# bf16 copies of the weights, kept in DRAM by the sample phase and read by the prompt phase

## The chip, the cores and the metric

One Trainium2 chip with 8 cores. Each core takes one prompt sequence of 2048 tokens and 16 of the 128 sample sequences; the weights are the same on every core. The metric is the device time of the slowest core, in microseconds, over a whole execution.

## What is computed

One layer of a hybrid decoder, for two groups of requests that share the weights:

```python
h   = rmsnorm(x, norm1_w) * (1 + sc1) + sh1
qkv, gdn_gate, beta_raw, a_raw, sq, sk, sv, ga, gb = split(h @ w_in)     # w_in: 1024 x 7696
o_a = gated_delta_rule(silu(causal_dwconv4(qkv)), beta, g)               # 8 heads, 128 x 128 state
y_a = gated_rmsnorm(o_a, gdn_gate) @ w_gdn_out
y_b = sliding_window_sink_attention(sq, sk, sv) @ w_swa_out              # window 128
x   = x + gt1 * ((sigmoid(ga) * y_a + sigmoid(gb) * y_b) @ w_o)
h2  = rmsnorm(x, norm2_w) * (1 + sc2) + sh2
gc  = causal_dwconv3(h2 @ w_ffn_gate) + ffn_conv_b                       # 1024 x 2816
x   = x + gt2 * ((silu(gc) * (h2 @ w_ffn_up)) @ w_ffn_down)
y   = rmsnorm(x, final_norm_w)
```

The prompt starts from empty states; the sample group has one token for each sequence, carried states of the delta rule (st_S), the convolutions, and caches of keys and values (st_k, st_v). All states are returned as well.

## The kernel before

**Weights.** They lie in DRAM as float32 and are used as bf16. Each load is a DMA issued by GpSimd (queue `pool`) that casts on the way into an SBUF tile [128, 8, 512] in bf16: 1024 KB, read as eight rows of 2 KB for each partition. The tiles form a ring: `nextw()` (L409) takes the next of the list `wlist['cur']`. Three tiles, `W8_0` to `W8_2` (L404), are always in it; in the second part of the sample phase two more are carved out of the arena, in the third part one, and in the merge and FFN stretches of a prompt block four (`FW`). `wload` (L415) issues a load. After the constants are built, GpSimd does nothing else: `pool_to` (L383) sends the compute operations written for it to VectorE.

**Order.** Every engine runs its instructions in the order in which the program writes them. `K.op` and `K.dma` (L113, L128) put a wait in front of an instruction for each object it reads or writes, from what `_deps` (L86) finds in `Tile.lw`, the last write, and `Tile.rd`, the reads since. A DMA counts on the semaphore of one object, its `semtile`. So a load into a tile waits for the last reader of this tile, and a second load into the same tile waits until the first has landed. `switch` (L169) makes the arena's tiles of one phase wait for those of another.

**Phases.** Modulation vectors from w_mod (12 loads). Then `sample_phase()` (L612), for 16 tokens, so that each weight tile is used in 8 or 32 short matmuls. Its first part loads q, k, v, gate and beta columns of w_in (9 loads, L710 to L717, ring of 3), then runs the delta rule over st_S with loads and stores on SP's queue. The second part loads the attention columns (3 loads, ring of 5), copies st_k and st_v through SBUF (L832 to L838) and attends. The third (L906 to L961, ring of 4) loads the branch gates, the three square matrices, gate, up and down: 28 loads. Then four prompt blocks of 512 tokens (L974): RMSNorm, a 16-column load, eight heads of the delta rule with four loads of 128 columns into one tile (L1026, L1027), attention, the merge with four loads of 128 columns into one tile for each of 8 steps (L1375 to L1378), w_o, gate and up by 256 columns (L1407), down (L1433). Each block loads all of these weights anew.

Of the kernel before, what the change touches and what calls it, by code (L numbers as in the profile page):

```python
# [8 lines left out]
BF16 = mybir.dt.bfloat16  # L9
# [263 lines left out]
def build_nc(debug=False, nblk=NBLK, do_sample=True, stop=None):  # L273
    nc = bass.Bass("TRN2", target_bir_lowering=False)

    def din(name, shape):
        return nc.dram_tensor(name, list(shape), F32, kind="ExternalInput").ap()
# [16 lines left out]
    w_in = din("w_in", [D, INW])  # L294
# [4 lines left out]
    w_gdn_out = din("w_gdn_out", [D, D])  # L299
    swa_sinks = din("swa_sinks", [16])  # L300
    w_swa_out = din("w_swa_out", [D, D])
    w_o = din("w_o", [D, D])
    w_ffn_gate = din("w_ffn_gate", [D, DFF])
    w_ffn_up = din("w_ffn_up", [D, DFF])
    ffn_conv_w = din("ffn_conv_w", [3, DFF])
    ffn_conv_b = din("ffn_conv_b", [1, DFF])
    w_ffn_down = din("w_ffn_down", [DFF, D])
# [15 lines left out]
    with ExitStack() as es:  # L323
        k = K(nc, es)
# [17 lines left out]
        try:  # L342
# [66 lines left out]
            def nextw():  # L409
                wl = wlist['cur']  # L410
                t_ = wl[ring['w8'] % len(wl)]
                ring['w8'] += 1
                return t_

            def wload(src, ncols, c0=0, tile=None):  # L415
                if tile is None:
                    tile = nextw()
                k.dma('pool', tile[:, :, c0:c0 + ncols], src.rearrange("(c p) n -> p c n", p=128), writes=[tile])
                return tile

            with ExitStack() as es2:
# [47 lines left out]
                for half in range(2):  # L469
                    b = k.bank()  # L470
                    for g in range(6):
                        wt = wload(w_mod[:, (half * 6 + g) * 512:(half * 6 + g + 1) * 512], 512)
                        for j in range(4):
                            jj = g * 4 + j
                            for kk in range(8):
                                k.mm(b[:, jj * 17:(jj + 1) * 17], wt[:, kk, j * 128:(j + 1) * 128], scT[:, kk, :], [wt, scT], [b],
                                     start=(kk == 0), stop=(kk == 7))
                    k.tt(modT[:, half * 24:(half + 1) * 24, :], b[:, 0:24 * 17].rearrange("p (c r) -> p c r", r=17),
                         bc(bmT[:, half * 24:(half + 1) * 24], 2, 17), ALU.add, [b, bmT], [modT])
                    k.rel(b)  # L480
# [131 lines left out]
            def sample_phase():  # L612
# [97 lines left out]
                for g_ in range(6):  # L710
                    wt = wload(w_in[:, OFF_QKV + g_ * 512:OFF_QKV + (g_ + 1) * 512], 512)
                    tok_mm(hTs, wt, 0, 512, qkv_p[g_ // 2][0:NS, (g_ % 2) * 512:(g_ % 2 + 1) * 512], qkv_p[g_ // 2])
                for g_ in range(2):
                    wt = wload(w_in[:, OFF_GATE + g_ * 512:OFF_GATE + (g_ + 1) * 512], 512)
                    tok_mm(hTs, wt, 0, 512, gate_s[0:NS, g_ * 512:(g_ + 1) * 512], gate_s, func=AF.Silu)
                wt = wload(w_in[:, OFF_BETA:OFF_BETA + 16], 16)
# [103 lines left out]
                for i_ in range(3):  # L820
                    try:
                        W2x.append(c2("W2x%d" % i_, [128, 8, 512], BF16))
                    except AssertionError:
                        break
                k.switch('S1', 'S2')
                wlist['cur'] = W8 + W2x
                for g_ in range(2):
                    wt = wload(w_in[:, OFF_SQ + g_ * 512:OFF_SQ + (g_ + 1) * 512], 512)
                    tok_mm(hTs, wt, 0, 512, q_s[:, g_ * 512:(g_ + 1) * 512], q_s, scale=0.125)
                wt = wload(w_in[:, OFF_SK:OFF_SK + 512], 512)  # L830
# [19 lines left out]
                for a_ in range(2):  # L850
                    k.tr(b[:, a_ * 128:(a_ + 1) * 128], scT[:, a_ * 8:(a_ + 1) * 8, :].rearrange("p s h -> p (s h)"), identf[:], [scT, identf], [b])
                k.op('dve', lambda e: e.tensor_reduce(out=mx_s[:], in_=b[:, 0:256].rearrange("p (a q) -> p a q", q=128), axis=AX.X, op=ALU.max),
                     reads=[b], writes=[mx_s])
# [45 lines left out]
                for i_ in range(3):  # L899
                    try:  # L900
                        W3x.append(c3("W3x%d" % i_, [128, 8, 512], BF16))
                    except AssertionError:
                        break
                k.switch('S2', 'S3')
                wlist['cur'] = W8 + W3x
                for g_ in range(4):  # L906
                    wt = wload(w_in[:, OFF_GA + g_ * 512:OFF_GA + (g_ + 1) * 512], 512)
                    tok_mm(hTs, wt, 0, 512, gab[:, g_ * 512:(g_ + 1) * 512], gab, func=AF.Sigmoid)
                for g_ in range(2):
                    wt = wload(w_gdn_out[:, g_ * 512:(g_ + 1) * 512], 512)  # L910
                    tok_mm(onTs, wt, 0, 512, yab[:, g_ * 512:(g_ + 1) * 512], yab)
                for g_ in range(2):
                    wt = wload(w_swa_out[:, g_ * 512:(g_ + 1) * 512], 512)
# [5 lines left out]
                for g_ in range(2):  # L919
                    wt = wload(w_o[:, g_ * 512:(g_ + 1) * 512], 512)  # L920
# [8 lines left out]
                for (wsrc, dstT, is_gate) in ((w_ffn_gate, gT, True), (w_ffn_up, uT, False)):  # L929
                    for g_ in range(6):  # L930
                        n = 512 if g_ < 5 else DFF - 5 * 512
                        wt = wload(wsrc[:, g_ * 512:g_ * 512 + n], n)
# [17 lines left out]
                for hf in range(2):  # L950
                    b = k.bank()
                    for kg in range(3):
                        nk = 8 if kg < 2 else NFC - 16
                        wt = nextw()
                        k.dma('pool', wt[:, 0:nk, :], w_ffn_down[kg * 1024:kg * 1024 + nk * 128, hf * 512:(hf + 1) * 512].rearrange("(c p) n -> p c n", p=128),
                              writes=[wt])
                        for kk in range(nk):
                            kf = kg * 8 + kk
                            k.mm(b[0:NS, :], aTs[:, kf, :], wt[:, kk, :], [aTs, wt], [b], start=(kf == 0), stop=(kf == NFC - 1))
                    k.tt(mix_s[:, hf * 512:(hf + 1) * 512], b[0:NS, :], gtok2[0:NS, hf * 512:(hf + 1) * 512], ALU.mult, [b, gtok2], [mix_s])  # L960
                    k.rel(b)  # L961
# [3 lines left out]
                k.act(rs1[0:NS, :], rs1[0:NS, :], AF.Exp, [rs1], [rs1], scale=-0.5)  # L965
                k.stt(ys[:], xs_3[:], rs1[0:NS, :], fnw_bc[0:NS, :], ALU.mult, ALU.mult, [xs_3, rs1, fnw_bc], [ys])
                k.dma('sp', y_s, ys[:], reads=[ys])
                k.switch('S3', 'G')
                wlist['cur'] = W8

            if do_sample:
                sample_phase()

            for blk in range(nblk):  # L974
                t0 = blk * TB
# [13 lines left out]
                wt = wload(w_in[:, OFF_BETA:OFF_BETA + 16], 16)  # L989
# [264 lines left out]
                wt = wload(w_in[:, OFF_SK:OFF_SK + 512], 512)  # L1254
# [32 lines left out]
                for half in range(2):  # L1287
                    wt = wload(w_in[:, OFF_SQ + half * 512:OFF_SQ + (half + 1) * 512], 512)
# [84 lines left out]
                for j in range(8):  # L1373
                    wt = nextw()
# [30 lines left out]
                for jp in range(NFC // 2):  # L1405
                    wt = nextw()
# [21 lines left out]
                for hf in range(2):  # L1428
                    bs = [k.bank() for _ in range(4)]
                    for kg in range(3):  # L1430
                        nk = 8 if kg < 2 else NFC - 16
                        wt = nextw()
                        k.dma('pool', wt[:, 0:nk, :], w_ffn_down[kg * 1024:kg * 1024 + nk * 128, hf * 512:(hf + 1) * 512].rearrange("(c p) n -> p c n", p=128),  # L1433
                              writes=[wt])
                        for kk in range(nk):
                            kf = kg * 8 + kk
                            for t in range(4):
                                k.mm(bs[t][:, :], actT[:, kf, t * 128:(t + 1) * 128], wt[:, kk, :], [actT, wt], [bs[t]], start=(kf == 0), stop=(kf == NFC - 1))
                    for t in range(4):
                        k.tt(sga[:], bs[t][:, :], g2bc[:, hf * 512:(hf + 1) * 512], ALU.mult, [bs[t], g2bc], [sga])  # L1440
                        k.tt(x1[t][:, hf * 512:(hf + 1) * 512], x1[t][:, hf * 512:(hf + 1) * 512], sga[:], ALU.add, [x1[t], sga], [x1[t]], eng='pool')
                    k.rel(*bs)
# [70 lines left out]
```

How the kernel before makes its waits and increments, by code:

```python
    def _deps(self, e, reads, writes):  # L86
        deps = {}
        def add(kv):
            k_, v = kv
            if deps.get(k_, 0) < v:
                deps[k_] = v
        for t in reads:
            if t.lw:
                add(t.lw)
            if getattr(t, 'excl', False):
                for kv in t.rd.items():
                    if kv[0] != e:
                        add(kv)
        for t in writes:
            if t.lw:
                add(t.lw)
            for kv in t.rd.items():
                add(kv)
        for k_, v in deps.items():
            if k_ == e and e == 'pe':
                continue
            if self.seen[e].get(k_, 0) >= v:
                continue
            self.eng[e].wait_ge(self.sem[k_], v)
            self.seen[e][k_] = v
# [1 line left out]
    def op(self, e, fn, reads=(), writes=()):  # L113
# [2 lines left out]
        self._deps(e, reads, writes)  # L116
        ins = fn(self.eng[e])
        ins.then_inc(self.sem[e], 1)
        self.cnt[e] += 1
# [60 lines left out]
    def barrier(self):  # L180
        for e in self.eng:
            for T in self.tiles:
                if T.dkey is not None and self.seen[e].get(T.dkey, 0) < T.dcnt:
                    self.eng[e].wait_ge(self.sem[T.dkey], T.dcnt)
                    self.seen[e][T.dkey] = T.dcnt
            for k_ in self.eng:
                if k_ != e and self.cnt[k_] > 0 and self.seen[e].get(k_, 0) < self.cnt[k_]:
                    self.eng[e].wait_ge(self.sem[k_], self.cnt[k_])
                    self.seen[e][k_] = self.cnt[k_]
```

## Time and profile before

| | us |
|---|---|
| median of 2 runs | 5885.04 (5884.02 to 5886.05) |
| the profiled execution | 5915.62 |
| span of its slowest core (core 5) | 5914.6 |
| spans of all cores | 5863.3 to 5914.6 |
| busy: TensorE / VectorE / ScalarE / GpSimd | 3115.8 / 2573.0 / 1405.6 / 397.2 |

The rows are of core 5 in the profiled execution; their times count from the span's start. The sample phase ends at about 1000 us, and the four prompt blocks take the rest. GpSimd's busy time is almost only that of issuing DMAs. A DMA share is that of the core's 16 DMA engines, and it can go above 1 where packets overlap. Line numbers are mostly those of helpers: L135 is every DMA, L210 every matmul, L221 every transpose, L234 every tensor_tensor; what tells the place is the tile or tensor named, and the time.

### The profile page before, as it was taken

What the parts mean: (1) busy time and instruction counts of PE and PEld (TensorE: products, weight loads), DVE (VectorE), ACT (ScalarE), POOL (GpSimd) and SP (SyncE); (2) the same over time, 40 slices, a digit from 0 to 9 for tenths busy, and PEclk for the clock granted to TensorE, in tenths of its full rate; (3) what the DMA queues carried; (4) which work ended last, traced back from release to release, by engine and by line L of the source; (5) the groups of instructions that cost most, each with busy time, mean ns of one, the idle gap of its engine ahead of it and who ended that gap; (6) DMA issues with size and microseconds to landing.
All of it is one profiled execution on the core that took longest, in us unless ns stands there. A gap on an engine that the chain in (4) does not pass through costs nothing.

```text
span 5914.6 us, 54545 instructions; the slowest of 8 cores (5863.3 to 5914.6 us)
## 1 busy us (share of the span) xinstructions
PE 3115.8 (53%) x16013; PEld 1651.9 (28%) x16013; DVE 2573.0 (44%) x5382; ACT 1405.6 (24%) x3147; POOL 397.2 (7%) x470
## 2 busy tenths in 40 slices
PE   2542153556652754655536735565357355565386
PEld 2110011333322322333323323333233133333232
DVE  1341131555544343555543435555434255554434
ACT  0000001222223313222233132222233222222421
POOL 1000001000001110000011000000111000000110
PEclk9755576555565885555568955555667655555578
DMA  8633149211014752011055531100447311116465
GB/s 110 113 92 67 44 63 138 22 15 15 8 17 41 88 81 34 8 15 15 9 49 65 75 57 15 15 9 14 38 49 103 49 17 15 15 15 15 41 86 67
DMA packets 540671, 266.84 MB, mean 45 GB/s; under 512 B 292463, under 2 KB 535904, under 8 KB 540227
## 3 DMA queue, kind: packets, MB, share of 16 engines
q0 software_dynamic: 459200, 209.38, 30.6%
q1 hardware_dynamic: 81180, 53.96, 4.2%
q8 instruction: 136, 2.23, 0.2%
q14 instruction: 155, 1.27, 0.1%
HBM read 449.80 MB, written 22.83 MB: 80 GB/s over the span
## 4 chain that ended last, share of the span: by engine, by line
PE 43%; DVE 25%; ACT 11%; issue 9%; DMA 7%; SPq 3%; DVEq 1%; ACTq 0%; another core or an unknown queue 0%; POOL 0%; POOLq 0%
PE psum L210 40%; DVE arena L234 14%; ACT arena L231 6%; DVE arena L244 5%; SPq L135 3%; PE psum L221 3%; ACT arena L250 3%; DVE arena L252 1%; DMA arena<-st_S 1%; DVE arena L1314 1%; ACT hT L231 1%; DMA W<-w_mod 1%; DVEq L110 1%; DVE arena L238 1%; DMA arena<-w_ffn_down 1%
## 5 line engine op out<-in xcount | busy, mean ns | idle before, releaser
L210 PE MATMUL psum<-arena 64*64 64x128 bf16 (+9 forms) x7174 | 1115.7, 314 | 489.7 <-DVE arena L234 328.3
L210 PEld LDWEIGHTS psum<-arena 64*64 64x64 bf16 (+6 forms) x7174 | 768.5, 170 | 894.4 <-issue 774.3
L250 ACT ACTIVATE arena<-psum 64x256 bf16<-64x256 f32 (+4 forms) x984 | 448.6, 475 | 1399.0 <-PE psum L210 1019.6
L234 DVE TENSOR_TENSOR arena<-psum,arena 64x256 bf16<-64x256 f32 (+8 forms) x1032 | 507.8, 527 | 481.3 <-PE psum L210 241.0
L234 DVE TENSOR_TENSOR arena<-arena 128x1024 f32<-128x1024 f32 (+11 forms) x445 | 373.8, 843 | 479.3 <-ACT arena L231 270.2
L210 PE MATMUL psum<-hT,W 128*128 128x512 bf16 x2080 | 555.4, 431 | 27.2 <-DVE arena L252 18.0
L221 PE MATMUL psum<-identb,arena 128*128 128x128 bf16 (+2 forms) x1344 | 151.0, 291 | 676.8 <-DVE arena L234 647.2
L231 ACT ACTIVATE arena<-arena 128x256 bf16<-128x256 f32 (+7 forms) x533 | 294.7, 553 | 624.9 <-DVE arena L234 306.2
L234 DVE TENSOR_TENSOR arena<-arena,psum 64x128 f32<-64x128 f32 (+4 forms) x696 | 267.1, 384 | 365.7 <-PE psum L210 271.6
L135 POOL DMA_DIRECT2D W<-w_in x186 | 163.2, 878 | 3259.3 <-PE psum L210 2774.1
L221 PEld LDWEIGHTS psum<-identb,arena 128*128 128x128 bf16 (+2 forms) x1344 | 121.4, 146 | 761.7 <-issue 761.7
L210 PEld LDWEIGHTS psum<-hT,W 128*128 128x128 bf16 x2080 | 218.8, 108 | 334.9 <-issue 186.8
L210 PE MATMUL psum<-hT,arena 128*128 128x512 bf16 x1120 | 274.3, 406 | 34.7 <-DVE arena L252 24.3
L210 PE MATMUL psum<-arena,Esel 16*128 16x512 f32 (+1 forms) x160 | 121.5, 929 | 268.3 <-DVE arena L234 268.3
L231 ACT ACTIVATE arena<-psum 128x512 f32<-128x512 f32 (+3 forms) x170 | 99.4, 586 | 579.2 <-PE psum L210 412.6
L244 DVE SCALAR_TENSOR_TENSOR arena<-arena,cwT 128x512 f32<-128x512 f32 x288 | 216.3, 751 | 30.7 <-DVE arena L244 0.9
L231 ACT ACTIVATE arena<-psum,arena 64x128 f32<-64x128 f32 (+1 forms) x258 | 92.3, 358 | 549.2 <-DVE arena L238 276.7
L210 PE MATMUL psum<-arena,onesb 128*128 128x512 bf16 x64 | 37.4, 584 | 332.3 <-DVE arena L234 332.3
L221 PE MATMUL psum<-identb,xn 128*128 128x128 bf16 (+1 forms) x272 | 31.9, 290 | 319.2 <-DVE xn L238 300.9
L231 ACT ACT_TABLE_LOAD x89 | 114.2, 1283 | 301.6 <-PE psum L210 171.3
L210 PE MATMUL psum<-arena,Um 64*64 64x512 f32 (+1 forms) x72 | 63.7, 986 | 196.6 <-DVE arena L234 196.6
L210 PEld LDWEIGHTS psum<-hT,arena 128*128 128x128 bf16 x1120 | 113.7, 103 | 190.3 <-issue 114.5
(215 smaller groups left out, 3260.7 us busy)
## 6 DMA issues: line engine op xcount, KB each, us to landing
W<-w_in POOLq DMA_DIRECT2D x156, 256.0 KB, 4.3
W<-w_in POOLq DMA_DIRECT2D x25, 1024.0 KB, 9.8
arena<-st_S SPq DMA_DIRECT2D x32, 512.0 KB, 5.2
arena<-w_ffn_gate POOLq DMA_DIRECT2D x27, 512.0 KB, 8.3
arena<-w_ffn_up POOLq DMA_DIRECT2D x26, 512.0 KB, 6.3
W<-w_mod POOLq DMA_DIRECT2D x12, 1024.0 KB, 18.1
W<-w_ffn_down POOLq DMA_DIRECT2D x10, 1024.0 KB, 15.3
arena<-w_ffn_down POOLq DMA_DIRECT2D x10, 1024.0 KB, 13.1
```

The source lines that it names most:

```text
L110: self.eng[e].wait_ge(self.sem[k_], v)
L135: self.eng[q].dma_start(out=out, in_=in_, **kw).then_inc(self.sem[T.dkey], 16)
L210: self.op('pe', lambda e: e.matmul(out, lhsT=lhsT, rhs=rhs, start=start, stop=stop), reads=r, writes=w)
L221: self.op('pe', lambda e: e.transpose(out=out, in_=in_, identity=ident), reads=r, writes=w)
L231: self.op('act', lambda e: e.activation(out=out, in_=in_, func=func, **kw), reads=r, writes=w)
L234: self.op(eng, lambda e: e.tensor_tensor(out=out, in0=in0, in1=in1, op=op), reads=r, writes=w)
L238: self.op(eng, lambda e: e.tensor_scalar(out=out, in0=in0, scalar1=s1, scalar2=None, op0=op0), reads=r, writes=w)
L244: self.op('dve', lambda e: e.scalar_tensor_tensor(out=out, in0=in0, scalar=scalar, in1=in1, op0=op0, op1=op1), reads=r, writes=w)
L250: self.op('act', lambda e: e.activation(out=out, in_=in_, func=AF.Copy), reads=r, writes=w)
L252: self.op(eng, lambda e: e.tensor_copy(out=out, in_=in_), reads=r, writes=w)
L1314: k.op('dve', lambda e: e.tensor_reduce(out=mx[:], in_=sc[:], axis=AX.X, op=ALU.max), reads=[sc], writes=[mx])
```

## The change

In the sample phase each load of a weight matrix other than w_mod is followed by a store: the bf16 tile goes from SBUF to a DRAM tensor of the same shape (`w_in_bf` and six more), with rows of 1 KB. In the prompt phase the same slices are read from there, as bf16, by the same queue into the same tiles. The stores are issued by GpSimd, each two loads late (`flush_stores(2)`), and the rest at the ends of the three parts. One `Tile` stands for each DRAM tensor, so a store waits, on GpSimd, for the landing of its load and of the store before it to the same tensor, and a load into an SBUF tile waits for the store that reads this tile. A prompt load waits for the last store to its tensor; it counts on the SBUF tile's semaphore (`semtile`). Number and shape of the prompt's loads stay, and so do the engines' other instructions.

```diff
--- before.py
+++ after.py
@@ -412,10 +412,40 @@
                 ring['w8'] += 1
                 return t_
 
+            WCACHE = {}
+            if do_sample:
+                for nm_, ap_ in (("w_in", w_in), ("w_gdn_out", w_gdn_out), ("w_swa_out", w_swa_out), ("w_o", w_o),
+                                 ("w_ffn_gate", w_ffn_gate), ("w_ffn_up", w_ffn_up), ("w_ffn_down", w_ffn_down)):
+                    h_ = nc.dram_tensor(nm_ + "_bf", list(ap_.shape), BF16)
+                    tk_ = Tile(None, nm_ + "_bf")
+                    k.tiles.append(tk_)
+                    WCACHE[ap_.tensor.name] = (h_, tk_)
+            wmode = {'m': 'plain', 'pend': []}
+
+            def cache_ap(src):
+                h_, tk_ = WCACHE[src.tensor.name]
+                return bass.AP(h_, src.offset, [list(x_) for x_ in src.ap]), tk_
+
+            def flush_stores(keep):
+                while len(wmode['pend']) > keep:
+                    (dst_, tk_, tile_, tap_) = wmode['pend'].pop(0)
+                    k.dma('pool', dst_, tap_, reads=[tile_], writes=[tk_])
+
+            def wdma(tile, tile_ap, src2d):
+                if wmode['m'] == 'prompt' and src2d.tensor.name in WCACHE:
+                    csrc, tk_ = cache_ap(src2d)
+                    k.dma('pool', tile_ap, csrc.rearrange("(c p) n -> p c n", p=128), reads=[tk_], writes=[tile], semtile=tile)
+                    return
+                k.dma('pool', tile_ap, src2d.rearrange("(c p) n -> p c n", p=128), writes=[tile])
+                if wmode['m'] == 'sample' and src2d.tensor.name in WCACHE:
+                    cdst, tk_ = cache_ap(src2d)
+                    wmode['pend'].append((cdst.rearrange("(c p) n -> p c n", p=128), tk_, tile, tile_ap))
+                    flush_stores(2)
+
             def wload(src, ncols, c0=0, tile=None):
                 if tile is None:
                     tile = nextw()
-                k.dma('pool', tile[:, :, c0:c0 + ncols], src.rearrange("(c p) n -> p c n", p=128), writes=[tile])
+                wdma(tile, tile[:, :, c0:c0 + ncols], src)
                 return tile
 
             with ExitStack() as es2:
@@ -822,6 +852,7 @@
                         W2x.append(c2("W2x%d" % i_, [128, 8, 512], BF16))
                     except AssertionError:
                         break
+                flush_stores(0)
                 k.switch('S1', 'S2')
                 wlist['cur'] = W8 + W2x
                 for g_ in range(2):
@@ -901,6 +932,7 @@
                         W3x.append(c3("W3x%d" % i_, [128, 8, 512], BF16))
                     except AssertionError:
                         break
+                flush_stores(0)
                 k.switch('S2', 'S3')
                 wlist['cur'] = W8 + W3x
                 for g_ in range(4):
@@ -952,8 +984,7 @@
                     for kg in range(3):
                         nk = 8 if kg < 2 else NFC - 16
                         wt = nextw()
-                        k.dma('pool', wt[:, 0:nk, :], w_ffn_down[kg * 1024:kg * 1024 + nk * 128, hf * 512:(hf + 1) * 512].rearrange("(c p) n -> p c n", p=128),
-                              writes=[wt])
+                        wdma(wt, wt[:, 0:nk, :], w_ffn_down[kg * 1024:kg * 1024 + nk * 128, hf * 512:(hf + 1) * 512])
                         for kk in range(nk):
                             kf = kg * 8 + kk
                             k.mm(b[0:NS, :], aTs[:, kf, :], wt[:, kk, :], [aTs, wt], [b], start=(kf == 0), stop=(kf == NFC - 1))
@@ -965,11 +996,15 @@
                 k.act(rs1[0:NS, :], rs1[0:NS, :], AF.Exp, [rs1], [rs1], scale=-0.5)
                 k.stt(ys[:], xs_3[:], rs1[0:NS, :], fnw_bc[0:NS, :], ALU.mult, ALU.mult, [xs_3, rs1, fnw_bc], [ys])
                 k.dma('sp', y_s, ys[:], reads=[ys])
+                flush_stores(0)
                 k.switch('S3', 'G')
                 wlist['cur'] = W8
 
             if do_sample:
+                wmode['m'] = 'sample'
                 sample_phase()
+                flush_stores(0)
+                wmode['m'] = 'prompt'
 
             for blk in range(nblk):
                 t0 = blk * TB
@@ -1430,8 +1465,7 @@
                     for kg in range(3):
                         nk = 8 if kg < 2 else NFC - 16
                         wt = nextw()
-                        k.dma('pool', wt[:, 0:nk, :], w_ffn_down[kg * 1024:kg * 1024 + nk * 128, hf * 512:(hf + 1) * 512].rearrange("(c p) n -> p c n", p=128),
-                              writes=[wt])
+                        wdma(wt, wt[:, 0:nk, :], w_ffn_down[kg * 1024:kg * 1024 + nk * 128, hf * 512:(hf + 1) * 512])
                         for kk in range(nk):
                             kf = kg * 8 + kk
                             for t in range(4):
```

## Rows read from the trace of the kernel before

**Rows 1.** The page: queue, memory, chain, and one row of DMA issues.

```profile
q0 software_dynamic: 459200, 209.38, 30.6%
...
HBM read 449.80 MB, written 22.83 MB: 80 GB/s over the span
...
PE 43%; DVE 25%; ACT 11%; issue 9%; DMA 7%; SPq 3%; DVEq 1%; ACTq 0%; another core or an unknown queue 0%; POOL 0%; POOLq 0%
...
W<-w_in POOLq DMA_DIRECT2D x25, 1024.0 KB, 9.8
```

**Rows 2.** Waits of TensorE, 1000 to 5915 us: total, times, longest; first and last.

```profile
PE psum L210 <- DVE arena L234: 926.8, 322, 18.1
...
PE psum L210 <- issue: 0.3, 2, 0.2
```

**Rows 3.** Waits of all engines, the same stretch, same columns.

```profile
POOL W L135 <- DMA W<-w_in: 521.7, 123, 7.6
...
ACT arena L231 <- DMA y_p<-arena: 65.0, 12, 8.2
...
ACT xn L231 <- DMA xres<-x_p: 26.2, 4, 7.0
```

**Rows 4.** Busy time by stretch, then granted clock, DMA share, GB/s.

```profile
828.00:998.00 170.00, 70.71 (x557) 30.67 (x555) 25.46 (x45) 10.98 (x16) 24.38 (x28) 0.63 1.09 152
1000.00:1880.00 880.00, 457.51 (x2596) 274.51 (x2596) 446.44 (x1006) 253.04 (x584) 53.69 (x61) 0.57 0.22 24
1880.00:2035.00 155.00, 91.73 (x464) 45.95 (x464) 55.63 (x104) 55.35 (x129) 16.60 (x19) 0.80 0.48 61
2035.00:2160.00 125.00, 92.47 (x396) 38.97 (x397) 63.67 (x131) 28.36 (x45) 13.92 (x16) 0.90 0.67 90
2214.00:3446.00 1232.00, 673.36 (x3596) 374.47 (x3596) 583.81 (x1262) 348.87 (x785) 85.78 (x98) 0.64 0.30 38
```

**Rows 5.** Waits of TensorE, 828 to 1000 us.

```profile
PE psum L210 <- DMA W<-w_ffn_up: 26.4, 5, 6.8
```

**Rows 6.** DMA view, 828 to 1000 us; GB/s in 40 equal slices.

```profile
GB/s 114 156 158 167 152 177 151 153 176 152 151 178 171 154 151 196 195 58 139 132 168 146 159 190 146 155 163 162 147 165 158 158 158 134 160 200 205 71 61 43
...
q0 software_dynamic: 28282, 25.12, 107.2%
...
arena<-w_ffn_down POOLq DMA_DIRECT2D x1, 768.0 KB, 18.4
```

**Rows 7.** DMA view, 712 to 790 us.

```profile
q1 hardware_dynamic: 4136, 4.19, 15.1%
```

**Rows 8.** Timeline of GpSimd, start and duration, loads of both sample ends.

```profile
167.40 0.89 POOL L135 DMA_DIRECT2D W<-w_in  x1 [38.68 <-PE psum L210]
...
972.99 0.82 POOL L135 DMA_DIRECT2D arena<-w_ffn_down  x1 [2.97 <-PE psum L210]
```

**Rows 9.** Timeline of TensorE: tiles of the first part, st_S loop, head 0.

```profile
180.75 3.26 PE L210 MATMUL psum<-W,hTs 128*16 128x512 bf16 x8 [10.77 <-DMA W<-w_in]
...
208.74 3.76 PE L210 MATMUL psum<-W,hTs 128*16 128x512 bf16 x16 [3.14 <-DMA W<-w_in]
...
245.17 3.87 PE L210 MATMUL psum<-arena,OH 128*16 128x512 f32 x8 [0.62 <-DVE arena L234]
...
1046.62 3.60 PE L210 MATMUL psum<-hT,W 128*128 128x512 bf16 x8
```

**Rows 10.** DMA view, 1160 to 1660 us.

```profile
W<-w_in POOLq DMA_DIRECT2D x3, 1024.0 KB, 8.6
```

**Rows 11.** Pieces of the chain in order of time, start and duration.

```profile
482.76 110.75 SPq L135
...
599.10 80.40 SPq L135
```

**Rows 12.** DMA view, 595 to 685 us.

```profile
GB/s 24 24 28 24 24 24 24 24 25 24 24 24 24 24 24 24 25 24 24 24 24 24 24 24 25 24 24 24 24 24 24 24 25 24 24 24 24 25 24 19
...
q1 hardware_dynamic: 2146, 2.16, 6.8%
```

## The prediction

> **What bounds the kernel now.** I read the page's queues and its chain first [rows 1]. The software queue of GpSimd moves 209.38 MB as written, the HBM is read for 449.80 MB: the weights lie in HBM as float32 and are cast on the way, so a 1024 KB tile costs 2.10 MB of HBM reads. The chain that ended last has 7% DMA. The question is where this 7% lies.
>
> The waits of TensorE, split at 1000 us, answer it [rows 2]. After 1000 us, in the four prompt blocks, what TensorE waits for is VectorE and ScalarE; no DMA is among its waits, for any weight. The waits for DMA that other engines have there are GpSimd's own (it spaces its loads), 65.0 us for y_p and 26.2 us for x_p [rows 3]. Weight loads run far ahead of use: the ring of tiles covers them. The table by stage says the same [rows 4]: the merge and FFN stretches of a block have DMA shares of 0.48 and 0.67, the GDN stretch 0.22. In the sample phase it is otherwise: its last stretch, 828 to 998 us, has DMA share 1.09 at 152 GB/s [rows 4], and TensorE waits there for tile after tile of weights, 26.4 us for w_ffn_up alone [rows 5]. So the sample phase is the place that waits for weight DMAs, and the prompt phase is not.
>
> **What it removes.** In the prompt each weight DMA reads half the bytes. Its issue stays one instruction of 0.9 us [rows 8], its packets keep their number and their size at the SBUF end, and the four loads into one tile still wait for each other. Since no compute instruction waits for a weight there, I cost the saving at 0: it is hidden behind the VectorE, TensorE and ScalarE chain, some 1230 us a block [rows 4]. If that cover were gone, the price would be GpSimd's own spacing; it is not gone. At most the y_p and x_p waits could shrink, 91 us in all [rows 3]; these are bounds, and mostly fixed latency of short transfers. I take 0, with 0 to 30 us of gain for the range (a third of 91).
>
> **What it adds.** One store for each sample-phase load, on the same queue: 9 loads of the first part (8 tiles of 1024 KB and one of 32 KB), 3 in the second, 28 in the third. With a tile at 1024 KB, the third part's first three (of w_in) are issued early, at 483 us, and what is loaded after 828 us is 23.5 tiles: w_in 1, the three square matrices 6, gate and up 11, down 5.5. A store waits for the landing of its load and, because the cache of one tensor is one object for the tracker, for the landing of the store before it. The next load into that SBUF tile waits for the store.
>
> Price of a store. The nearest row is o_k_s and o_v_s: SBUF to HBM in the same 1 KB packets, on SP's queue: 4136 packets, 15.1% of 16 engines in 78 us [rows 7], so 15.1% x 78 x 16 / 4136 = 45.6 ns a packet, and 1024 packets over 16 engines 2.9 us. While loads keep the queue full there is a second bound, the HBM: 25.12 MB were written by the queue in 172 us [rows 6]; 24 tiles, of which 23.5 landed from 828.2 to 991.4 us, 6.94 us each, and a tile reads 2.10 MB. A store adds 1.05 MB, so half of it, 3.5 us. I take 3.5, since loads reach 200 and 205 GB/s in a few 4.3 us slices of this stretch and average 151 [rows 6], which looks like cores sharing a limit. Bounds: 1.4 us (if loads could run at the 205 GB/s of the best slices, 5.1 us a tile, 5.1 + 2.9 = 8.0 against 6.9, rounded up), and 6.9 (a store as dear as a load).
>
> The Trainium skill, HBM Reference, section Access, says that two cores of a pair get about 358 GB/s each when both stream. By that figure a load with its store (3.15 MB) would take an estimated 8.8 us where I take 10.4, and the third part would lose some 42 us where I say 80. The trace shows the loads alone at 2 x 151 = 302 GB/s of reads, below the page's figure, so I keep the row.
>
> *First part, 126 to 212 us.* It has a ring of 3 tiles. Loads 0 to 2 land before x_s is normalised and cost nothing more. Load 3 is issued at 167.40, when TensorE frees its tile, load 7 is used at 208.74 [rows 8, 9]; now the tiles come 7.0 us apart, (208.74 - 180.75) / 4, with three in flight. After the change load i+3 waits for store i; that store was issued behind loads i+1 and i+2, so the queue is empty when load i+3 starts, and only one load and one store are ever in flight. A 1024 KB load alone lands 8.6 us after issue [rows 10]. With its store (3.5) and a wake-up (0.3) that is 12.4 us a tile. Load 3 lands at 167.4 + 8.6 = 176, load 7 at 176 + 4 x 12.4 = 225.6, the store that frees the 16-column tile at 229.5, that load at 233 (32 KB, 3.2 us). The beta matmul, which ends at 212.5 now, ends at 234.5: **+22 us**. All that follows waits on it, since TensorE's order is fixed. Bounds +10 (store at 1.4, load at 7.0) and +40 (store at 6.9, load at 9.8, the median of all [rows 1]). The leftover stores and two query loads then fall into the first st_S loop, whose 512 KB loads just keep up with 4.5 us (3.87 + 0.62) an iteration [rows 9]: **+3**.
>
> *Second part, 483 to 828 us.* st_k and st_v have 127 partitions and go through one of the 16 engines: their 4.2 MB take 483 to 685 us, SP's issue stands 110.75 and 80.40 us on the chain [rows 11], and that engine runs at 24 GB/s, 6.8% of sixteen, without a gap [rows 12]. Weight tiles spread over 16 engines, so each tile stored in this time takes 64 packets of that engine. Stores of w_in's SQ0, SQ1, SK and GA0 fall here: 4 x 64 x 45.6 ns = **+12 us** (bounds 8 and 16). The other 15 engines are idle and cost nothing.
>
> *Third part, 828 to 991 us.* The ring has 4 tiles, so a load can stand behind each store, and the queue stays full: the price is throughput. Stores issued ahead of the last load's end: those of 22.75 tiles. 22.75 x 3.5 = **+80 us** (32 to 157).
>
> *The handover.* The last stores land some 14 us after the last down load; the prompt's first tiles then come 4 x 5 us later. The last down load is issued at 972.99 and lands 18.4 us later, at 991.4 [rows 6, 8]; head 0's matmul starts at 1046.62, 55 us after it [rows 9], and needs about 34: 0, with 21 us to spare. The four x_p loads are on SP and wait for none of it.
>
> **Sum.** 22 + 3 + 12 + 80 = +117 us on an execution of 5915.6 us (span 5914.6, slowest core), 1.97%. The median of the runs is 5885.04, 0.5% below the profiled one; scaled, 5885 + 116 = 6001 us.
>
> **Rivals.**
> *Headroom.* Stores use the other direction of the links and cost 1.4 us each. For it: 205 GB/s slices, and q0's share above 100%, packets overlapping. Against it: 151 on average. Third part +32, the rest 10 + 8: +50, 5935 us; with 2.9 us a store, +100, 5985.
> *A serial chain in the third part too.* A store waits for the one before it, and if landing in HBM under load takes longer than the load beside it covers, each tile takes the 12.4 us of the first part: 22.75 x (12.4 - 6.94) = 124, with the rest 161: 6045 us. The point from which it decides is a landing delay beyond about 5 us (a load's time in the queue) after a store's last packet.
> The Trainium skill, DMA: Bandwidth & Descriptors, section on the anatomy of one DMA on the SWDGE path, says that most of the fixed 2.0 us is the write's receipt and that HBM is the heaviest target. It speaks for this rival; no store from GpSimd stands in this trace.
> *Not slower.* The prompt gains: with half the reads, x_p and y_p and the loads of the neighbour core land sooner. One mechanism, in the prompt's SP transfers; it decides if it gives back more than 116 us. All it has there is 91 us of waits, and no weight wait. Even all of it with the main sum leaves +26, 5911 us; only together with headroom does it reach 5844.
> *The handover bites.* If the flush holds GpSimd for more than 35 us where I say 14, block 0's first head starts late, us for us: at 65 us it costs 30 more, 6031.
> *The change does not do what it says*, so prompt loads still read float32: excluded by the source tensor's type.
>
> **How the numbers follow.** Forecast 0.43; headroom 0.25; serial chain 0.20; not slower 0.05; handover 0.07. The range, 8 in 10, reaches down to 5940, near headroom's low end, and up to 6095: third part at 6.9 us a store (157), first part 35, second 16, the loop 3, +211. A measurement of this kernel tells about 2%, 118 us, from no change. The forecast stands at this boundary: of its 0.43 half is slower, with all of serial chain and handover, and nothing of headroom. Slower 0.49, same 0.47, faster 0.04.
>
> **What the profile after would show.** Right: TensorE's waits for DMA after 1000 us (shifted) still absent; HBM reads down by some 150 MB, written up by 39 MB; tiles 12 us apart in the first part and 10.4 in the third; the st_k, st_v stretch 12 us longer; the prompt blocks each as long as before. Wrong: a prompt block shorter by over 8 us; 8 us a tile in the third part (headroom), or over 12 (chain); TensorE waiting for w_in at the start of block 0 (handover).

## The result and the profile after

| | before | after |
|---|---|---|
| median, us | 5888.50 (10 runs) | 6038.54 (11 runs) |
| profiled execution, us | 5915.62 | 6012.43 |
| core 3 in it, span | 5870.6 | 6011.4 |

The ratio is 1.0235, with a 95% interval of 1.0198 to 1.0272: slower by some 138 us. The interval reaches just below 2%, so that the loss is at least 2% is likely and not certain. In some executions the cores of one die show a lower granted clock than the others and take longer; the ratio leaves the slowest of these out (the medians of the table lie 150 us apart), and in the profiled execution of before cores 4 to 7 stand at 0.637 against 0.649 and 31 us longer. The rows ahead of the prediction are of one of these, core 5. So the stages are compared here on the same core of both, core 3, and as medians over cores; against core 5 the loss would look like 97 us only.

The page after, the same lines as [rows 1]: q0's packets, MB and share, the HBM, the chain.

```profile
q0 software_dynamic: 108560, 248.74, 18.1%
...
HBM read 292.38 MB, written 62.19 MB: 59 GB/s over the span
...
PE 40%; DVE 26%; ACT 11%; DMA 10%; issue 9%; SPq 4%; DVEq 1%; ACTq 0%; another core or an unknown queue 0%; POOL 0%; POOLq 0%
```

These rows are of core 3, the slowest after, and [rows 1] of core 5, the slowest before. The HBM is read for 157 MB less and written for 39 MB more. Yet the chain now has 10% DMA where it had 7%. The packets of q0 fell from 459200 to 108560, which I had not forecast; more on it below.

**The prompt phase gained nothing.** Waits of TensorE from 1135 us on (engine, releaser: total us, times, longest), the answer to [rows 2]:

```profile
PE psum L210 <- DVE arena L234: 922.2, 320, 18.1
PE psum L221 <- DVE arena L234: 646.1, 96, 10.0
...
PE psum L210 <- issue: 0.5, 3, 0.2
```

No DMA is in the list, and VectorE's entries are the old ones (926.8 us for the first before, 647.2 for the second). The waits for DMA of the other engines in the same stretch, as [rows 3]:

```profile
POOL W L135 <- DMA W<-w_in_bf: 438.3, 124, 9.9
...
ACT arena L231 <- DMA y_p<-arena: 57.2, 12, 5.7
...
ACT xn L231 <- DMA xres<-x_p: 31.4, 4, 9.4
```

GpSimd waits less for the w_in loads into W, 438.3 us for 521.7; y_p and x_p together stand at 88.6 us for 91.2. Busy time by stretch of block 0, shifted by the sample phase's delay, with the granted clock, DMA share and GB/s at the end of each line, as in [rows 4]:

```profile
1135.00:2010.00 875.00, 459.95 (x2596) 275.38 (x2596) 444.02 (x1000) 250.03 (x575) 55.03 (x62) 0.57 0.09 25
2010.00:2165.00 155.00, 91.47 (x460) 45.75 (x461) 57.88 (x110) 53.98 (x130) 15.51 (x18) 0.79 0.21 58
2165.00:2290.00 125.00, 87.61 (x380) 36.86 (x378) 64.14 (x131) 31.95 (x53) 14.31 (x17) 0.88 0.32 93
```

The DMA shares are less than half of before (0.09, 0.21, 0.32 for 0.22, 0.48, 0.67), and for all that the phase is not shorter. From the first beta matmul of block 0 to the end, core 3 takes 4839.9 us, and 4839.4 before.

**The sample phase by parts.** Each part's end is an instruction of the timelines: the beta matmul's end (first part), the issue of the load that waits for the last o_S_s (the two loops over st_S), the issue of the first load after the attention (second part), the last down matmul (third part), the first beta matmul of block 0 (handover). Medians over the 8 cores, us:

| | before | after | difference | predicted |
|---|---|---|---|---|
| first part, from 0 | 210.8 | 246.0 | +35 | +22 |
| loops over st_S | 267.1 | 269.0 | +2 | +3 |
| second part | 342.5 | 353.6 | +11 | +12 |
| third part | 164.2 | 251.9 | +88 | +80 |
| handover | 44.7 | 47.9 | +3 | 0 |
| sum | | | +139 | +117 |

The first part on GpSimd of core 3 (start, duration; the idle time before and its releaser in brackets): a load and the store two loads behind it go out together, and then GpSimd waits for that store.

```profile
167.98 0.88 POOL L135 DMA_DIRECT2D W<-w_in  x1 [28.57 <-PE psum L210]
168.85 0.90 POOL L135 DMA_DIRECT2D w_in_bf<-W  x1
183.95 0.87 POOL L135 DMA_DIRECT2D W<-w_in  x1 [14.21 <-PE psum L210]
184.81 0.90 POOL L135 DMA_DIRECT2D w_in_bf<-W  x1
198.80 0.87 POOL L135 DMA_DIRECT2D W<-w_in  x1 [13.10 <-DMA w_in_bf<-W]
```

TensorE in the same part: one weight tile each, and the wait for the load. In [rows 9] these lines stood 7.0 us apart.

```profile
180.64 3.57 PE L210 MATMUL psum<-W,hTs 128*16 128x512 bf16 x8 [9.24 <-DMA W<-w_in]
195.03 3.57 PE L210 MATMUL psum<-W,hTs 128*16 128x512 bf16 x8 [10.82 <-DMA W<-w_in]
208.69 3.57 PE L210 MATMUL psum<-W,hTs 128*16 128x512 bf16 x8 [10.09 <-DMA W<-w_in]
225.71 3.57 PE L210 MATMUL psum<-W,hTs 128*16 128x512 bf16 x8 [13.44 <-DMA W<-w_in]
239.30 3.57 PE L210 MATMUL psum<-W,hTs 128*16 128x512 bf16 x8 [10.02 <-DMA W<-w_in]
246.12 0.34 PE L210 MATMUL psum<-W,hTs 128*16 128x16 bf16 x8 [3.25 <-DMA W<-w_in]
```

They are 14.7 us apart, (239.30 - 180.64) / 4. The third part, core 3, 872 to 1124 us, q0's packets, MB and share as in [rows 6]:

```profile
DMA packets 32074, 50.22 MB, mean 199 GB/s; under 512 B 848, under 2 KB 25936, under 8 KB 32016
...
q0 software_dynamic: 31968, 49.55, 103.2%
```

49.55 MB instead of 25.12 pass with the engines as full as before (103.2%). Of the MB, 24.6 are loads, which read twice as much from the HBM, and 24.9 are stores: 2 x 24.6 + 24.9 = 74 MB through the HBM in 252 us, 294 GB/s, where it was 302 GB/s in [rows 6]. The second part and the handover, pieces of the chain of core 3 (start, us), the first of the kernel before and the others of the changed one:

```profile
480.54 107.12 SPq L135
...
515.32 121.45 SPq L135
...
642.41 80.35 SPq L135
...
1130.83 7.43 DMA xres<-x_p
```

The first of SP's two long issues [rows 11] takes 121.45 us for 107.12 on the same core (110.75 on core 5). Four stores are issued beside it, at 516.34 to 563.78 us. The second, with none beside it, takes 80.35 us, as before. The last line is the first x_p load, issued while the last stores are still under way: 7.43 us, for 3.97 before on core 3 (4.02 on core 5).

### The profile page after: what moved, and what is told of

It reads as the page before. It is cut to its first block, busy times and chain, and to the rows that moved or that the text cites. A ratio compares the mean times of both kernels' runs of the same rounds, so it can differ in the third digit from the quotient of the medians.

```text
span 6011.4 us, 54638 instructions; the slowest of 8 cores (6001.4 to 6011.4 us)
## 1 busy us (share of the span) xinstructions
PE 3083.6 (51%) x16013; PEld 1639.5 (27%) x16013; DVE 2573.7 (43%) x5382; ACT 1402.0 (23%) x3147; POOL 435.5 (7%) x510
## 3 DMA queue, kind: packets, MB, share of 16 engines
q0 software_dynamic: 108560, 248.74, 18.1%
## 4 chain that ended last, share of the span: by engine, by line
PE 40%; DVE 26%; ACT 11%; DMA 10%; issue 9%; SPq 4%; DVEq 1%; ACTq 0%; another core or an unknown queue 0%; POOL 0%; POOLq 0%
PE psum L210 37%; DVE arena L234 13%; ACT arena L231 6%; DVE arena L244 5%; SPq L135 4%; ACT arena L250 3%; PE psum L221 3%; DMA w_in_bf<-W 2%; DVE arena L252 1%; DMA arena<-st_S 1%; DVE arena L1349 1%; ACT hT L231 1%; DMA W<-w_mod 1%; DVEq L110 1%; DMA w_ffn_up_bf<-W 1%
## 5 line engine op out<-in xcount | busy, mean ns | idle before, releaser
L210 PE MATMUL psum<-hT,W 128*128 128x512 bf16 x2080 | 540.6, 422 | 33.2 <-DVE arena L252 23.8
L135 POOL DMA_DIRECT2D W<-w_in_bf x172 | 152.2, 885 | 3173.6 <-PE psum L210 2782.4
L210 PE MATMUL psum<-hT,arena 128*128 128x512 bf16 x1120 | 257.1, 386 | 44.5 <-DVE arena L252 35.2
## 6 DMA issues: line engine op xcount, KB each, us to landing
w_in_bf<-W POOLq DMA_DIRECT2D x13, 1024.0 KB, 13.5
```

The source lines that it names most:

```text
L135: self.eng[q].dma_start(out=out, in_=in_, **kw).then_inc(self.sem[T.dkey], 16)
L210: self.op('pe', lambda e: e.matmul(out, lhsT=lhsT, rhs=rhs, start=start, stop=stop), reads=r, writes=w)
```

## Experiments

The theory (A): all of the loss is in the sample phase, each store costs transfer time on full engines in the third part, the first part pays for a ring of three tiles with stores two loads late, and the prompt gains nothing because its ring of tiles covers the loads. Rivals (B): the prompt does gain and the stores cost more than is seen; the third part is bound by the chain of one store waiting for the other rather than by bytes; the first part's 14 us a tile are contention. The parts are medians over the 8 cores of one profiled execution. Three kernels (half stores, an object for each slice, lone loads) were run once, so only their parts are read, not their whole time.

**The change again.**

> The changed kernel itself, for comparison on one chip. Its profiled execution stood, on core 3 against core 3 of the kernel before, 36 us later at the end of the first part (246.5 against 210.6), 14 us more in the second part, 88 us more in the third (10.6 us a tile), 4 us more in the handover, and 0.5 us more in all four prompt blocks. Both theories expect some 6010 to 6040 us again, ratio 1.02 to 1.025.

Measured: 1.0237 (1.0176 to 1.0297). First part to 244.5, second 354.0, third 249.3, handover 47.0 us. Profiled parts repeat within 3 us.

**Stores only.**

```diff
-                if wmode['m'] == 'prompt' and src2d.tensor.name in WCACHE:
+                if False:
```

> The stores of the changed kernel stay, and the prompt phase reads the float32 weights as before. Theory A (all of the loss is the sample phase's stores, and the prompt's halved reads bring nothing, since no compute instruction waits for a weight there): same time as the changed kernel within 10 us, prompt blocks 4840 us after the first beta matmul. Theory B (the reads do bring something, and the stores cost more than the 140 us seen): this kernel is slower than the changed one, by 20 us or more, and its prompt blocks are longer by that.

Measured: 1.0225 (1.0173 to 1.0277), the changed kernel's own ratio on the same chip being 1.0237. The parts: 245.5, 353.1, 248.3, 47.0 us; the prompt phase 4838.8 us on cores 0 to 3, for 4835.3 with the bf16 reads on the same cores and 4838.8 before. Theory A holds: reading the copies is worth less than the few us that this can tell, writing them is the whole loss.

**Half of each store.**

(the `if False` of the run before stands here too)

```diff
 ...
+                    nh_ = cd3.shape[1] // 2
+                    wmode['pend'].append((cd3[:, 0:nh_, :], tk_, tile, tile_ap[:, 0:nh_, :]))
```

> As the kernel with stores only, but each store writes only the first half of the tile's row chunks (512 KB of 1024): half the bytes and packets, the same number of stores and waits. The prompt reads float32. Theory A (the third part is bound by bytes): its tiles come at 6.9 + 1.75 = 8.7 us, so it takes some 205 us from 828 on where it took 164 before and 252 with whole stores. Theory B (a serial chain of waits and landings): the third part stays near 240 us, since only 1.5 us of transfer goes from each tile. In the first part both expect little: 12 us a tile instead of 13.9.

This kernel leaves the second half of each copy unwritten, and its prompt reads float32. Measured: third part 205.6 us, against 248.3 with whole stores and 164.2 with none: 41 us for 84. Second part 348.8, +6 where whole stores give +11. First part to 235.2, +24 for +35. Number and order of the waits are those of whole stores, so most of the third part's loss goes by what is transferred, and not by the number of stores and waits. (Bytes and packets are halved together here, and no run parts them.) In the second part the first of SP's two issues on core 3 takes 112.30 us, between 107.12 and 121.45. In the third part 2 x 24.6 + 12.5 = 62 MB pass the HBM in 205.6 us: 300 GB/s once more. The first part is not halved: two thirds of its loss stay.

**Stores one load late.**

```diff
-                    flush_stores(2)
+                    flush_stores(1)
```

> Each store is issued one load late instead of two; nothing else changes. Theory A (the first part's 14 us a tile come from a ring of 3 tiles with stores two loads late: store i stands behind loads i+1 and i+2, and load i+3 waits for it with the queue empty): with stores one load late, load i+3 has load i+2 ahead of it while it waits, and the tiles come at about 10.5 us; the first part ends 12 to 17 us earlier. Theory B (the 14 us are transfer time under contention): no change in the first part. In the third part both expect little change, within 10 us either way. Whole kernel: A 10 to 20 us faster than the changed kernel, B the same.

Measured: first part to 229.5 us, 15 us earlier than the changed kernel on the same chip; third part 249.0, the same; whole kernel 1.0191 (1.0143 to 1.0239), an interval that overlaps the changed kernel's, so the gain stands in the parts and is not shown in the whole. GpSimd of core 3 in the first part:

```profile
189.59 0.88 POOL L135 DMA_DIRECT2D W<-w_in  x1
197.53 0.90 POOL L135 DMA_DIRECT2D w_in_bf<-W  x1 [7.06 <-PE psum L210]
198.42 0.88 POOL L135 DMA_DIRECT2D W<-w_in  x1
210.31 0.90 POOL L135 DMA_DIRECT2D w_in_bf<-W  x1 [11.01 <-DMA w_in_bf<-W]
211.20 0.88 POOL L135 DMA_DIRECT2D W<-w_in  x1
```

The store goes out ahead of the load now, and loads follow each other by 8.8 and 12.8 us instead of 13.5 to 16.7. So the place of the store in the queue was 15 of the 35 us. In this ring of three tiles the order is better; in the third part's ring of four it changed nothing. The handover took 44.5 us, as before the change, and the first x_p load of core 3 3.90.

**An object for each slice.**

```diff
+                    sl_ = Tile(None, tk_.name + str(len(k.tiles)))
 ...
+                    SLICES.setdefault(tk_.name, []).append(sl_)
-                    k.dma('pool', dst_, tap_, reads=[tile_], writes=[tk_])
+                    k.dma('pool', dst_, tap_, reads=[tile_], writes=[sl_])
 ...
```

> Each stored slice has an object and a semaphore of its own, so a store waits for the landing of its load only, not for the store before it; the prompt's loads wait for all stores to their tensor. Theory A (the third part is bound by bytes): 10.6 us a tile as in the changed kernel, third part 245 to 255 us. Theory B (the chain store waits for store bounds it): the tiles come at 8 to 9 us and the third part falls to some 200 us. In the first part both expect the same time as in the changed kernel, because the wait of load i+3 for store i stays.

Measured: third part 240.8 us, for 249.3 and 251.9 in the two profiles of the changed kernel. That is below theory A's 245 and far above B's 200: the wait of store for store costs 9 to 11 of 86 us, the bytes the rest. The handover is 44.5 us, as before the change. First part to 244.1, unchanged, as both expected.

**Lone loads.**

```diff
                 k.dma('sp', xs[:], x_s, writes=[xs])
+                wlist['cur'] = [W8[0]]
```

> The kernel before, with one tile instead of three in the ring of the first part, no stores at all: each load is issued when TensorE has read the one before, so a 1024 KB load is alone in its core's queue. It measures how long a lone load takes to land in this phase, where all 8 cores load at once. My prediction put 8.6 us for it, from a prompt block. If 8.6 holds here, the first part's 14 us a tile come from something beside the load; if it lands in 10 to 11 us, the term was mis-sized because the cores load in step.

Measured, on core 3, the issues and then the matmuls that wait for them:

```profile
171.88 0.87 POOL L135 DMA_DIRECT2D W<-w_in  x1 [14.92 <-PE psum L210]
186.83 0.88 POOL L135 DMA_DIRECT2D W<-w_in  x1 [14.07 <-PE psum L210]
200.78 0.87 POOL L135 DMA_DIRECT2D W<-w_in  x1 [13.07 <-PE psum L210]
```

```profile
182.35 3.57 PE L210 MATMUL psum<-W,hTs 128*16 128x512 bf16 x8 [11.01 <-DMA W<-w_in]
196.65 3.57 PE L210 MATMUL psum<-W,hTs 128*16 128x512 bf16 x8 [10.73 <-DMA W<-w_in]
211.11 3.57 PE L210 MATMUL psum<-W,hTs 128*16 128x512 bf16 x8 [10.89 <-DMA W<-w_in]
```

A lone load is used 10.5, 9.8 and 10.3 us after its issue (9.1 to 12.9 over the last six of them). The longest is the one beside which SP issues two 512 KB st_S loads, at 229.24 us. The 8.6 us of a prompt block does not hold in this phase. That the 8 cores load in step here may be the reason; no run here shows it.

**Splitting st_k and st_v, without and with the change.**

```diff
-                k.dma('sp', KC[0:127, :, :], st_k[:, 1:128, :].rearrange("s w c -> w s c"), writes=[KC])
+                for p0_, p1_ in ((0, 112), (112, 127)):
+                    k.dma('sp', KC[p0_:p1_, :, :], st_k[:, p0_ + 1:p1_ + 1, :].rearrange("s w c -> w s c"), writes=[KC])
```

(the same for VC and st_v)

> The kernel before, without the change, but the loads of st_k and st_v (127 partitions) are cut in 112 and 15 partitions. Reading: the 127-partition loads run on one engine of 16 and take 202 us on the chain. If that is right, they take some 20 to 30 us, the second part is shorter by 140 to 180 us, and the kernel is faster by as much, about 5730 us. If the split does not spread them, nothing changes.

Measured: 0.9787 of the kernel before (0.9734 to 0.9841), the second part 185.8 us for 342.5. The reading of the 127-partition loads was right: 157 us of the second part went with one DMA engine at work and the other fifteen all but idle (24 GB/s in [rows 12]). The whole kernel gains less by its ratio, some 125 us. On core 3, the slowest of the profiled execution, the four prompt blocks took 4898.8 us for 4839.4 before, at a granted clock of 0.628 over its span for 0.649; on core 6, at 0.655, they took 4835.5. Why the clock was lower there no run shows. This version beats both kernels. The Trainium skill, DMA: Bandwidth & Descriptors, in the section on why a DMA increments its semaphore by 16, says that a DMA runs on the largest number of engines up to 16 that divides the slowest dimension of both sides, one for 127 partitions. The trace agrees with 6.8% of sixteen in [rows 12].

> The changed kernel with the same split. If the 14 us which the change costs in the second part are the store packets on the one engine that carries st_k and st_v, they go with the split: the change then costs 125 us instead of 140, about 5855 us against 5730 for the split kernel without the change. If the stores cost there for another reason (waits in GpSimd's order), the 14 us stay or grow, since four stores and four loads in a row then no longer lie under a 200 us load.

Measured: 0.9982 (0.9917 to 1.0047), so the change costs here about 2% again; by the parts, 131 us where it was 139. The second part takes 192.8 us, 7.0 more than its counterpart. My expectation failed: the 11 us did not go, they became 7. SP's queue of core 3 shows where, first without the change, then with it (start, duration):

```profile
514.21 0.33 SPq L135 DMA_DIRECT2D arena<-st_v  x1
516.61 33.24 SPq L135 DMA_DIRECT2D arena<-arena  x32
550.03 0.43 SPq L135 DMA_DIRECT2D o_k_s<-arena  x1
```

```profile
542.57 0.33 SPq L135 DMA_DIRECT2D arena<-st_v  x1
543.41 48.59 SPq L135 DMA_DIRECT2D arena<-arena  x32
592.55 0.41 SPq L135 DMA_DIRECT2D o_k_s<-arena  x1
```

The 32 short copies of the new keys and values take 48.59 us instead of 33.24. Beside them runs what GpSimd's queue issues, a store and three loads of the third part in a burst:

```profile
547.12 0.89 POOL L135 DMA_DIRECT2D w_in_bf<-arena  x1 [8.04 <-DMA w_in_bf<-W]
548.00 2.67 POOL L135 DMA_DIRECT2D W<-w_in  x3
```

Without the change these loads went out at 483 us, ahead of the copies and right behind the load that waits for the last o_S_s; with it that load goes out at 516 and they at 548, since the stores stand between. The first four copies then take 9.88, 5.23, 4.46 and 4.99 us on the chain, and most of the others 1.66; without the change the first takes 3.39 and most of the others 1.66. So in the split kernel the stores cost 15 us by what they delay; 7 show, since st_k and st_v themselves now land sooner, with fewer loads beside them. In the unsplit kernel the copies come at 729 us, long after the burst, and the loss lies in the st_k and st_v stretch (on core 3 from 480.5 to 679.0 us before, from 515.3 to 728.7 after, 15 us longer), and half stores halve it, as a transfer sharing that one engine would.

**The cover taken away.** Two weight tiles in the prompt phase instead of three and seven, in both kernels:

```diff
-                wlist['cur'] = W8
+                wlist['cur'] = W8[0:2]
 ...
-                wlist['cur'] = W8 + FW
+                wlist['cur'] = W8[0:2]
```

> The kernel before with the cover taken away: the prompt phase uses two weight tiles throughout, instead of three in the GDN stretch and seven in the merge and FFN. A 1024 KB load lands 8.6 us after issue, a gate and up pair about 16.5 us after the first issue, and a pair is used in about 10 us, so with one tile loading while the other is used the FFN should wait some 7 us at each of 11 pairs, the merge and down steps some more: prompt blocks longer by 70 to 150 us each, and TensorE waits for weight DMAs appear. If they don't, the ring was not the cover.

> The changed kernel with the same two tiles in the prompt phase. The bf16 copies land sooner (a 1024 KB tile 6.1 us against 8.6, 512 KB 5 to 5.6 against 6 to 8): a gate and up pair takes about 12 us. If the halved reads were worth nothing only because the ring covered them, this kernel's prompt blocks are shorter than those of the kernel before with two tiles by 40 us or more each, and the whole kernel is no longer slower than its counterpart. If the loads are bound by fixed costs rather than bytes, the blocks are as long in both.

Measured: 6364.04 us without the change and 6299.62 with it, that is 1.0740 (1.0677 to 1.0804) and 1.0632 (1.0556 to 1.0707) of the kernel before. The prompt phase takes 5308.6 us and 5103.6 (medians of cores 0 to 3), for 4838.8 with the full ring. TensorE's two largest waits for weights, core 3, without the change and with it:

```profile
PE psum L210 <- DMA W<-w_swa_out: 224.6, 24, 15.0
PE psum L210 <- DMA W<-w_ffn_up: 194.4, 31, 26.8
```

```profile
PE psum L210 <- DMA W<-w_swa_out_bf: 151.7, 24, 11.2
...
PE psum L210 <- DMA W<-w_ffn_up_bf: 71.4, 19, 4.9
```

Now the halved reads are worth 205 us, 51 a block, and the change would pay, 139 us of stores against them. The whole kernels differ by 64 us, which fits 205 less 139. So the copies do land sooner; in the kernel as it is the ring of tiles hides all of it.

## Why the prediction was right, and where it was off

- **Where the loss is and that the prompt gains nothing**: right, and shown twice, by stores only (the same time) and by two tiles (205 us appear as soon as the cover goes).
- **Third part, 3.5 us a tile**: right in kind. 88 us over 22.75 tiles are 3.9 us. Half the bytes cost half, and 9 to 11 us are the wait of store for store, the serial rival in small. Without it 3.4 us a tile are left. The headroom rival is out (I put it at 1.4 us a store, though 8.0 less 6.9 is 1.1). The figure of the Trainium skill that I set beside it (HBM Reference; it stands in the section Specifications (TRN2), not in Access as I wrote; 358 GB/s: an estimated 42 us in this part) is missed twofold, since with the stores too the core gets some 300 GB/s of HBM traffic, as it did without.
- **First part, 12.4 us a tile, +22**: the mechanism was right, the term of the load mis-sized. The tiles came 14.7 us apart. A load alone takes some 10 us in this phase, not the 8.6 of a prompt block; with a store behind it, from 9.9 to 13.4. The longest, 225.71 - 212.29, again has the two st_S loads of SP beside it (issued at 213.56). The store's own part was 3.3 to 3.9 us where I said 3.5 and 0.3 for the wake-up. Load 3, which I had landing at 176, was used at 180.64: some 4 of the 13 us that were missing. The steps of four tiles are the other 9. My rows had a sign of it: load 3, issued at 167.40, was used at 180.75 [rows 8, 9], 13.35 us later and not 8.6, though with two more loads behind it.
- **Second part, +12**: right, 11, and at the place given, as SP's first issue and the half stores show. The packets were counted wrong: a store goes in 4 KB packets, 16 on each engine where I had 64 of 1 KB. That the price came out all the same, as if it went by bytes, I had not reasoned, and is luck. That "the other engines are idle and cost nothing" holds only for this kernel; split, the same stores delay loads into another transfer's way.
- **Handover, 0**: 3 us. The rival I weighed, w_in late for head 0, did not come; the x_p loads did. I had written that they wait for none of it: they have no wait, but share the engines with the last stores. Where these land earlier, with stores one load late or an object for each slice, the first x_p load takes 3.90 and 4.67 us on core 3 for 7.43, and the handover 44.5.
- **Packets "keep their number"**: wrong. For the prompt nothing in the sum hung on it; for the stores see the second part.
- **The boundary**: the sum came to 139 us for 117, nearly all from the first and third part, so the result lies in the upper half of the range, at 2.35%. No part's error hid another's.

## What to carry to other kernels

A saving in traffic is worth what waits for that traffic: look for the transfers among the waits of the compute engines, stage by stage, before counting bytes. A copy that is made in a phase with full DMA engines is paid there at its bytes, and if the tile it reads belongs to a short ring, at a whole load and store in series; in such a ring, of three tiles here, issue the store ahead of the next load. And a load on the chain at the rate of one engine is worth a look: here two loads of 127 partitions held 157 us of the second part.

## What the runs showed of the hardware that I had not expected

Loads and stores without a cast travel in larger packets than casting ones, although the access patterns have the same rows. In a GDN stretch of 500 us, the same 6.29 MB of weights in the changed kernel (packets, MB, share; then sizes and us to landing):

```profile
q0 software_dynamic: 1776, 6.29, 4.4%
...
W<-w_in_bf POOLq DMA_DIRECT2D x12, 256.0 KB, 3.7
W<-w_in_bf POOLq DMA_DIRECT2D x3, 1024.0 KB, 6.1
```

That is 3.5 KB a packet; with the cast from float32 the same loads took 15600 packets in 11.2% of the engines' time, 0.4 KB each. A 1024 KB tile lands after 6.1 us instead of 8.6 [rows 10], a 256 KB one after 3.7 instead of 4.3: the engines' time falls to less than half, the landing by a third at most. The Trainium skill, DMA: Bandwidth & Descriptors, section SWDGE vs HWDGE vs iDMA, prefers packets of at most 4096 B. The trace agrees: the copies come near that size, and the casting loads stay at a tenth of it. The stores share this. In the third part 32074 - 25936 = 6138 packets have 2 KB or more, and 24.9 MB of stores in them are 4 KB each. With a quarter of the packets that [rows 7] had made me count, they still cost 3.9 us a tile. What changes little from kernel to kernel in the third part is the HBM traffic, 294 to 317 GB/s (302 before, 294 with the stores, 300 with half of them, 317 with an object for each slice, whose queue moved 50.78 MB in 238 us on core 3). That a store's price goes by what it transfers is shown. What sets the limit is not. For the HBM, shared by cores, speaks only that this traffic stays nearly level. The core's own engines fit as well: they are full in every one of these kernels (103% to 107%), and the six tiles' worth of copies above took 4.4% of them in 500 us, 3.7 us a tile, near the 3.4 to 3.9 us of a store.
